# Expert weights of a 32-expert FFN: two of six 2 MB transfers per expert split into halves of 1 MB

### Which function is being tuned?

```python
def run_block(args):
    xb, e = args                                   # a block of gathered tokens, its expert
    gu = xb @ w_gu[e] + b_gu[e]                    # w_gu[e]: 1024 x 2048, 8 MB
    gate = jnp.minimum(gu[:, 0::2], SWIGLU_LIMIT)
    up = jnp.clip(gu[:, 1::2], -SWIGLU_LIMIT, SWIGLU_LIMIT)
    act = (up + 1.0) * gate * jax.nn.sigmoid(SWIGLU_ALPHA * gate)
    return act @ w_dn[e] + b_dn[e]                 # w_dn[e]: 1024 x 1024, 4 MB
```

### What was edited?

Pairs 0 (slots 0 and 1) and 10 (slots 10 and 11) go as two transfers of 1 MB, one per slot, each with its slot's semaphore. Inside the loop each half is issued after a wait for its own slot's read. TensorE waits for slots 1 and 11 too. The other four pairs are as before.

```diff
+HALVED = (0, NSLOT - 2)
...
+            def transfer(e, c):
+                dst, src = chunk(e, c)
+                if c not in HALVED:
+                    sp.dma_start(dst, src).then_inc(loaded[c], 16)
+                    return
+                for h in range(2):
+                    cols = slice(SLOT * h, SLOT * (h + 1))
+                    sp.dma_start(dst[:, cols], src[:, cols]).then_inc(loaded[c + h], 16)
...
-                dst, src = chunk(0, c)
-                sp.dma_start(dst, src).then_inc(loaded[c], 16)
+                transfer(0, c)
...
-                    if c + 1 == KT - 1:
-                        sp.wait_ge(S("gu_full"), first)
-                    elif c + 1 == NSLOT - 1:
-                        sp.wait_ge(S("d_full"), first)
-                    else:
-                        sp.wait_ge(slot_read, (NSLOT - 2) * (first - 1) + (NSTREAM + c + 2 - (c + 1) // KT))
                     dst, src = chunk(bass.ds(e, 1), c)
-                    sp.dma_start(dst, src).then_inc(loaded[c], 16)
+                    for h in range(2):
+                        if h == 0 and c not in HALVED:
+                            continue
+                        if c + h == KT - 1:
+                            sp.wait_ge(S("gu_full"), first)
+                        elif c + h == NSLOT - 1:
+                            sp.wait_ge(S("d_full"), first)
+                        else:
+                            sp.wait_ge(slot_read, (NSLOT - 2) * (first - 1) + (NSTREAM + c + h + 1 - (c + h) // KT))
+                        if c in HALVED:
+                            cols = slice(SLOT * h, SLOT * (h + 1))
+                            sp.dma_start(dst[:, cols], src[:, cols]).then_inc(loaded[c + h], 16)
+                        else:
+                            sp.dma_start(dst, src).then_inc(loaded[c], 16)
...
-                    if c % 2 == 0:
+                    if c % 2 == 0 or c - 1 in HALVED:
                         pe.wait_ge(loaded[c], 16 * x + 16 * (USES[c] + 1))
...
-                    if c % 2 == 0:
+                    if c % 2 == 0 or 7 + c in HALVED:
                         pe.wait_ge(loaded[8 + c], 16 * x + 16 * (USES[8 + c] + 1))
```

### Where does the old version spend its time?

How to read it: one execution, slowest core, us unless ns; L and a number is a source line. 1 busy time by engine, 2 the same in 40 slices (tenths; PEclk the granted TensorE clock), 3 DMA queues, 4 the chain that set the end, 5 groups by cost and what they waited for, 6 DMA issues and landing times.

```text
span 1357.4 us, 16501 instructions
## 1 busy us (share of the span) xinstructions
PE 1188.9 (88%) x6545; PEld 526.1 (39%) x6546; DVE 355.9 (26%) x808; ACT 206.1 (15%) x311; POOL 37.4 (3%) x60
## 2 busy tenths in 40 slices
PE   5899914479679999999999999999999999999996
PEld 3457603368443333333333333333333333333332
DVE  3941575554321211111111112111211112111112
ACT  2112312031301111111111111111111111111111
POOL 1210210000100000000000000000000000000000
PEclk8899967779859999999999999999999999999999
DMA  9742496102439999999999995999999999999993
GB/s 371 219 99 94 114 264 184 70 0 102 181 123 422 429 427 430 427 429 429 429 428 429 428 429 242 428 430 428 429 428 429 427 430 427 430 427 429 428 428 145
DMA packets 56779, 452.79 MB, mean 334 GB/s; under 512 B 11364, under 2 KB 22930, under 8 KB 32050
## 3 DMA queue, kind: packets, MB, share of 16 engines
q1 hardware_dynamic: 47712, 445.76, 79.0%
q10 hardware_dynamic: 7410, 3.83, 1.7%
q0 software_dynamic: 1632, 2.87, 1.5%
HBM read 450.11 MB, written 2.33 MB: 333 GB/s over the span
## 4 chain that ended last, share of the span: by engine, by line
DMA 43%; PE 42%; DVE 10%; issue 1%; ACT 1%; ACTq 1%; SPq 0%; DVEq 0%; POOLq 0%; POOL 0%
DMA arena<-in_exp_w_gu_dram 39%; PE psum L2108 18%; PE psum L2132 6%; PE psum L1634 6%; PE psum L1908 2%; PE psum L1565 2%; DMA arena<-s_lags 1%; DMA s_outputs<-arena 1%; DMA arena<-in_ada_w_dram 1%; PE psum L2079 1%; DVE arena L939 1%; PE psum L1680 1%; PE psum L2066 1%; DVE small L1534 1%; DVE small L1537 1%
## 5 line engine op out<-in xcount | busy, mean ns | idle before, releaser
L2108 PE MATMUL psum<-arena,small 128*64 128x512 f32 x2112 | 470.7, 597 | 36.6 <-DMA arena<-in_exp_w_gu_dram 36.5
L2108 PEld LDWEIGHTS psum<-arena,small 128*64 128x64 f32 x2112 | 145.3, 137 | 360.6 <-issue 282.2
L2132 PE MATMUL psum<-arena,small 128*64 128x512 f32 x1056 | 233.9, 595 | 0.0
L1530 DVE TENSOR_SCALAR small<-psum 128x512 f32<-128x512 f32 x33 | 22.8, 692 | 459.8 <-PE psum L2108 459.8
L2132 PEld LDWEIGHTS psum<-arena,small 128*64 128x64 f32 x1056 | 72.9, 137 | 142.8 <-issue 142.8
L896 ACT ACTIVATE small<-small 128x512 f32<-128x512 f32 x33 | 20.8, 630 | 509.4 <-DVE small L1530 509.4
L1504 DVE TENSOR_SCALAR small<-psum,ext 128x256 f32<-128x256 f32 x34 | 16.4, 484 | 284.8 <-PE psum L2072 284.8
L1634 PE MATMUL psum<-hbuf,arena 128*128 128x256 f32 (+1 forms) x240 | 79.5, 490 | 2.7 <-PE psum L1634 1.2
L2079 PE MATMUL psum<-small 64*128 64x256 f32 x544 | 76.9, 402 | 1.3 <-DVE small L939 1.3
L2050 PE MATMUL psum<-proj,ext 128*64 128x512 f32 x272 | 65.9, 606 | 1.6 <-DVE ext L1492 1.6
L2079 PEld LDWEIGHTS psum<-small 64*128 64x128 f32 x544 | 47.1, 186 | 35.8 <-issue 28.9
(11 more groups left out here) (349 smaller groups left out, 845.4 us busy)
## 6 DMA issues: line engine op xcount, KB each, us to landing
arena<-in_exp_w_gu_dram SPq DMA_DIRECT2D x128, 2048.0 KB, 23.4
arena<-in_exp_w_dn_dram SPq DMA_DIRECT2D x64, 2048.0 KB, 21.7
arena<-in_ada_w_dram SPq DMA_DIRECT2D x24, 1024.0 KB, 10.7
arena<-in_w_in_dram SPq DMA_DIRECT2D x8, 1024.0 KB, 18.5
arena<-in_w_out_dram SPq DMA_DIRECT2D x4, 1024.0 KB, 12.9
const<-const_dram SPq DMA_DIRECT2D x1, 1982.5 KB, 21.9
proj<-in_ctx_dram SPq DMA_DIRECT2D x2, 512.0 KB, 5.1
proj<-in_x_dram SPq DMA_DIRECT2D x2, 512.0 KB, 6.3
```

The costliest lines, as they stand in the source:

```text
L2108: ins = mm(psum[q, b_, :], hg[:, c % 4, c // 4, :], slot(c)[:, 1024 * h + 512 * b_:1024 * h + 512 * (b_ + 1)], start=False, stop=(c == KT ...
L2132: ins = mm(psum[q, 3, :], aT[:, j % 4, j // 4, :], slot(8 + c)[:, 1024 * a + 512 * h:1024 * a + 512 * (h + 1)], start=(j == 0), stop=(j == ...
```

### How long did it take before?

| | before |
|---|---|
| median of 3 runs | 1358.49 us (1354.62 to 1363.82) |
| profiled execution, its time | 1359.31 us |
| profiled execution, its span | 1357.4 us |
| TensorE matmul busy | 1188.9 us (88%), 470.7 of them at L2108, 233.9 at L2132 |
| TensorE waiting at L2108 for `w_gu` | 36.5 us, 39 times |
| SyncE queue: bytes, share of 16 engines | 445.76 MB, 79.0% |
| chain that ended last | DMA 43%, TensorE 42%, VectorE 10% |
| `w_gu` transfers, 2048 KB | 128, 23.4 us from issue to landing (median) |
| `w_dn` transfers, 2048 KB | 64, 21.7 us from issue to landing (median) |

### What did the forecast say?

The queue of weight transfers was taken to limit the expert loop. From 1358.5 us, 1.2 us gained at two restarts and 3 us lost to smaller packets gave about 1360 us, range 1353 to 1368.

### What happened to the run time?

Change in run time: +0.58%.

The changed kernel takes 1367.01 us (median of 7 runs, 1362.21 to 1371.06); the kernel before, in the same series, 1359.65 us (7 runs, 1354.62 to 1363.82). The ratio is 1.0058, 95% interval 1.0033 to 1.0083: slower by 7.9 us by the ratio.

A forecast was written before the change was run, and what follows sets the result against it.

The forecast's parts named there:

- The queue of weight transfers bounds the loop: Expert loop: transfers are already queued, so a release or landing earlier by a half pair only reorders waits; nothing gained.
- Small packets cost up to 3.7 us: Split pairs in the loop: 8 KB pieces cost 1.2% on a third of the bytes, over 31 experts; 3 us taken.
- The early release of slot 0: First item and after the two-item expert: slot 0 goes 1.8 us earlier, mostly given back; 0.6 us gained at each.
- The split of the last pair gives nothing at the end: End of loop: last w_dn pair lands some 9.8 us behind last w_gu pair, before TensorE reaches it; no gain.
- The strongest other way: Saturated queue: each of 62 added transfers leaves a 0.25 us bubble, giving 1374 us; slower by over 1% had chance 0.10.

### Why the prediction came out as it did

The main cause of the slowdown is the size of the packets. A half pair has 8 KB in a partition where a pair has 16 KB, and the loop over the experts is bound by the queue of weight transfers. A kernel was run with these two pairs in packets of 8 KB but still as single transfers of 2 MB. In it the time from one expert's last wait for w_gu to the next one's, the period, rose from 29.36 to 29.52 us, and the loop, from the start of the first item (an item is one expert with up to 64 of its tokens) to the last wait for w_gu, from 923.3 to 927.8 us. That is 4.4 of the 7.4 us that the changed kernel's loop gained. The other 3 us come from issuing both split pairs slot by slot. The queue has run dry at two points, at the first item and after the expert with two items. After each of these restarts the 16 DMA engines then land a transfer further apart (the trace has sixteen completions for each), and TensorE waits for the last of them.

- *The queue of weight transfers bounds the loop, so earlier releases and landings are worth nothing there.* Held in the full queue: the period was 29.53 us with the halves issued slot by slot and 29.52 us with both issued late. TensorE still waited 1.24 us for the last pair of w_gu and never for w_dn.
- *Small packets cost up to 3.7 us, of which 3 were taken.* The direction and the mechanism were right, the size was short. The estimate came from pieces of 4 KB at 413 GB/s against 428.6 for 16 KB, put down to a fixed cost of each packet; 3.7 us over 31 experts is about 7.5 ns for each packet on an engine. In the full queue with pieces of 8 KB it is 9.8 ns: 0.157 us per expert for 256 packets more, 16 on each of 16 engines. With all six pairs in 8 KB packets it is 9.5 ns (0.456 us for 48 on each engine), so it grows in proportion. The Trainium skill ("DMA: Bandwidth & Descriptors", section "Why small descriptors are slow (HBM only)") names a fixed overhead of about 3 cycles per packet and 32 bytes of descriptor metadata per operation, at 32 bytes a beat. With the 850 MHz that the section "Where 436 GB/s comes from" gives for the fabric, that would be some 4.7 ns, an estimate; the measured 9.5 to 9.8 ns decide.
- *The early release of slot 0, the first half of w_gu's first pair, gains 0.6 us at each of the two restarts, 1.2 us in all.* This is the step that failed, with the wrong sign. With both pairs split but issued only when the whole pair was read, the loop took 927.6 us; with both issued slot by slot 930.7 and, a second time, 930.3. The flow did start nearly 2 us sooner. But the step took the 16 engines as one flow, and counted what the head start left over as kept. The first engine to land w_gu's last pair after the second restart was indeed 0.7 to 0.9 us earlier in its item than with both issued late; the last was level in one profile and 1.0 us later in the other. For w_dn's first pair, which in each of these kernels is issued 22.85 us into the item, the first engine was no more than 0.2 us earlier and the last 1.6 to 1.7 us later. In the experts that follow, the first and the last landing of a transfer lay 3.1 to 3.5 us apart after the first restart, against 1.6 to 2.2 in the six kernels that issue the first pair late, and 2.0 to 2.5 after the second, against 0.6 to 1.2. Issued early alone, the last pair of w_dn gave a loop of 927.9 us, 0.2 more than both late. The first pair of w_gu alone gave 927.9 us too, but with a first item that happened to run 0.5 us faster; without that it costs 0.8 us. So most of the 3 us needs both. Why an engine falls behind when a queue that ran dry is filled again by half pairs is open.
- *The split of the last pair gives nothing at the end.* Held: 0.0 us of waiting for w_dn before and after, and from the last wait for w_gu to the end of the span it is 33.6 us in both.
- *The strongest other way: a bubble of 0.25 us for each added transfer.* It did not happen. With two transfers more per expert but packets of 16 KB the period was 29.36 us and the loop 923.9 us. The Trainium skill (same page, section "Anatomy of one DMA — SWDGE (gpsimd) path") calls the bubble of a semaphore's write tiny, about one cycle, for transfers that GpSimd issues. Here SyncE issues them, and the period shows no bubble either.

So the sum forecast +1.8 us where the loop gained 7.4: it was short by 1.4 us for the packets (3 for 4.4) and by 4.2 us for the early issues (a gain of 1.2 for a cost of 3). The time of 1360 us forecast was low by 7.0 us; the other 1.4 us are that the kernel before measured 1359.65 us over 7 runs and not the 1358.49 us of the first 3, and rounding. The range of 1353 to 1368 us held the 1367.01 us by 1 us. It was wide enough to cover a term of the wrong sign, and that it held says little for the step behind that term.

### What carries over to other kernels?

Where a queue is full, keep the contiguous piece of a packet as long as it was. Halving the pieces of a third of the bytes cost half a per cent of the loop. Two more transfers per expert, split along the partitions so that the pieces stayed at 16 KB, cost nothing in the period, by one run; but such halves are not slots, so they allow no earlier issue. Finer releases gained nothing here, neither in the full queue nor where it had run dry: there the head start met an issue that another engine fixes, and the DMA engines came out of it further apart. A consumer waits for the slowest of them, so look at the last landing and not only at the summed flow. Where a difference of a few us is in question, measure the loop from its own first instruction to its own last wait: here the part ahead of it moved by 6 us from run to run.

### What did the runs show of the hardware?

A packet cost 9.5 to 9.8 ns on its engine beyond its bytes, in transfers of 1 or 2 MB alike. Pieces of 8 KB are still not free of it: with a third of the bytes in them the full queue moved 12.58 MB in 29.52 us, 426 GB/s, and without them in 29.36 us, 429 GB/s.

The lag of the slowest DMA engine behind the fastest is set at a restart and then stays until the queue runs dry again. In the kernel before it was 2.14 to 2.16 us over the 13 experts ahead of the second restart and 0.60 to 0.72 us over the last 16.

The 16 matmuls ahead of the loop ran in 7.19 us at a granted clock of 0.50 (1.2 GHz) in the profile before, and in 4.35 us in the changed kernel's, where the granted clock averages 0.84 over them. Their code is the same, and in both the few us ahead of them were mostly small matmuls with waits between them. When the clock came back differed from run to run, and it explains 2.8 us of the 4.4 us by which the two profiles' first items differ.
